# A mixture-of-experts layer: 65 to 96 tokens in four column tiles for every matmul of an expert, and the expert's form chosen by a kind made on VectorE

## The diff under test

Experts of 65 to 96 tokens use four column tiles in the 512-wide up step and in the whole down projection too. The down result then lies in two layouts: columns 0 to 767 of a token group in its own tile, columns 768 to 1023 in the fourth tile. Three small copies move the latter to `y[.., 4, ..]`, and the scatter of the one-tile forms (96 and 128) makes two matmuls instead of one for its last two feature tiles, with masks (`M.form`) that zero whichever source doesn't apply. The number of tokens is turned into a kind (0 for 96, 1 for 64, 2 for 128, 3 for 256) on VectorE, and the forms are laid out in that order.

```diff
         M.hk = sb("hk", [P, NT, D])
-        M.count = sb("count", [1, NE + 1], mybir.dt.int32)
+        M.kind = sb("kind", [1, NE + 1], mybir.dt.int32)
+        M.form = sb("form", [P, 2, NE])
         phase_route(K, A, M)
...
         rows = sb("rows", [NE, 2, L])
+        kind = sb("kind", [1, 4, NE + 1])
         with nc.Block() as block:
...
                 for r in range(NT):
-                    mm = pe.matmul(K.ps[0:1, 3, 2 * NE:3 * NE + 1], K.a("ones")[:, 0:1], M.member[:, r, :],
+                    mm = pe.matmul(K.ps[:, 3, 2 * NE:3 * NE + 1], K.a("ones"), M.member[:, r, :],
                                    start=(r == 0), stop=(r == NT - 1))
...
                 dve.wait_ge(s("numbers"), 1)
-                dve.tensor_copy(M.count[:], K.ps[0:1, 3, 2 * NE:3 * NE + 1])
+                dve.tensor_copy(kind[:, 3, :], K.ps[0:1, 3, 2 * NE:3 * NE + 1])
+                dve.tensor_scalar(M.form[:, 0, :], K.ps[:, 3, 2 * NE:3 * NE], 96.5, None, ALU.is_gt)
+                dve.tensor_scalar(M.form[:, 1, :], K.ps[:, 3, 2 * NE:3 * NE], 96.5, None, ALU.is_lt)
                 dve.tensor_copy(M.rank[:, :, 0:NE], K.ps[:, 3, 0:NT * NE].rearrange("p (t e) -> p t e", t=NT))\
                     .then_inc(s("rank"), 1)
+                dve.wait_ge(s("rank"), 1)
+                number = kind[:, 3, :]
+                dve.tensor_scalar(kind[:, 0, :], number, 64.0, None, ALU.is_le)
+                dve.tensor_scalar(kind[:, 1, :], number, 128.0, None, ALU.is_gt)
+                link(dve.tensor_scalar(kind[:, 2, :], number, 96.0, 2.0, ALU.is_gt, ALU.mult))
+                link(dve.tensor_tensor(kind[:, 0, :], kind[:, 0, :], kind[:, 1, :], ALU.add))
+                dve.tensor_tensor(M.kind[:], kind[:, 0, :], kind[:, 2, :], ALU.add)
                 for x in range(NE):
...
         pick_in = sb("pick_in", [P, NT, L])
-        pick_out = sb("pick_out", [P, 3, L])
+        pick_out = sb("pick_out", [P, 5, L])
         xg = sb("xg", [P, KT, L])
-        y = sb("y", [P, 4, 512])
+        y = sb("y", [P, 5, 512])
 
...
                                     took(mm)
-                            elif N == 96 and w_ == 1024:
+                            elif N == 96:
+                                cw = w_ // 4
                                 for i in range(12):
                                     c, t = i // 3, i % 3
-                                    r, j = i // 4, i % 4
-                                    mm = pe.matmul(K.ps[32 * j:32 * j + 32, 4 + r // 2, (r % 2) * 256:(r % 2 + 1) * 256],
-                                                   xg[:, k, 32 * t:32 * t + 32], w[:, kk, 256 * c:256 * (c + 1)],
-                                                   start=(first and r % 2 == 0), stop=last, skip_group_check=True)
+                                    j, a = i % 4, i // 4 * cw
+                                    mm = pe.matmul(K.ps[32 * j:32 * j + 32, 4 + a // 512, a % 512:a % 512 + cw],
+                                                   xg[:, k, 32 * t:32 * t + 32], w[:, kk, cw * c:cw * (c + 1)],
+                                                   start=(first and a % 512 == 0), stop=last, skip_group_check=True)
                                     took(mm)
...
                             starts = [q * P for q in range(w_ // 2 // P)]
-                        elif N == 96 and w_ == 1024:
-                            starts = [q * P for q in range(6)]
+                        elif N == 96:
+                            starts = [q * P for q in range(3 * w_ // 4 // P)]
                         else:
...
                                     took(mm)
-                            elif N == 96 and w_ == 1024:
-                                for half in range(2):
-                                    for t in range(3):
-                                        i = q // 2 * 3 + t
-                                        c0 = i // 4 * 256 + q % 2 * P + i % 4 * 32
-                                        mm = pe.matmul(K.ps[32 * t:32 * t + 32, half, :], src[:, 0, c0:c0 + 32],
-                                                       w[:, q % CT, half * 512:(half + 1) * 512], start=first, stop=last,
-                                                       skip_group_check=True)
+                            elif N == 96:
+                                per = nq // 4
+                                for r in range(3):
+                                    for j in range(4):
+                                        t, c = (j, r) if j < 3 else (r, 3)
+                                        i = q // per * 3 + t
+                                        c0 = (i // 4 * per + q % per) * P + i % 4 * 32
+                                        mm = pe.matmul(K.ps[32 * j:32 * j + 32, r // 2, (r % 2) * 256:(r % 2 + 1) * 256],
+                                                       src[:, 0, c0:c0 + 32], w[:, q % CT, c * 256:(c + 1) * 256],
+                                                       start=(first and r % 2 == 0), stop=last, skip_group_check=True)
                                         took(mm)
...
                                            pick_out[64 * j:64 * j + 64, 2, :], start=True, stop=True)
+                        elif tiles == 1 and f >= 6:
+                            pe.matmul(o, y[:, 1, f % 4 * P:(f % 4 + 1) * P], pick_out[:, 3, :],
+                                      start=True, stop=False)
+                            mm = pe.matmul(o, y[0:96, 4, (f - 6) * P:(f - 5) * P], pick_out[0:96, 4, :],
+                                           start=False, stop=True)
                         else:
...
 
-                def by_count(tokens, step, sizes):
+                def by_kind(kind, step, sizes):
...
                     if len(sizes) == 1:
-                        step(sizes[0])
+                        step(sizes[0][1])
                         return
-                    with pe.If(tokens < sizes[0] + 1):
-                        step(sizes[0])
+                    with pe.If(kind < sizes[0][0] + 1):
+                        step(sizes[0][1])
                     with pe.Else():
-                        by_count(tokens, step, sizes[1:])
+                        by_kind(kind, step, sizes[1:])
 
...
                 with turns(nc, pe, NE) as e:
-                    tokens = pe.value_load(M.count[0:1, bass.ds(e, 1)], min_val=0, max_val=L)
-                    by_count(tokens, lambda N: expert(e, N), EXPERT_SIZES)
+                    kind = pe.value_load(M.kind[0:1, bass.ds(e, 1)], min_val=0, max_val=3)
+                    by_kind(kind, lambda N: expert(e, N), list(enumerate(EXPERT_KINDS)))
                     pe.wait_ge(s("pick_in"), e + 2)
                     pe.wait_ge(s("evB"), e * NS + NS)
-                    next_tokens = pe.value_load(M.count[0:1, bass.ds(e + 1, 1)], min_val=0, max_val=L)
-                    by_count(next_tokens, lambda N: gather(e + 1, N, m0 + PER - 1), [P, L])
+                    next_kind = pe.value_load(M.kind[0:1, bass.ds(e + 1, 1)], min_val=0, max_val=3)
+                    by_kind(next_kind, lambda N: gather(e + 1, N, m0 + PER - 1), [(2, P), (3, L)])
                     pe.wait_ge(s("y_act"), e * 2 + 2)
...
                     pe.wait_ge(s("pick_out"), e + 1)
-                    by_count(tokens, lambda N: scatter(e, N), [N for N in EXPERT_SIZES if N != 96])
+                    by_kind(kind, lambda N: scatter(e, N), [(0, P), (1, 64), (2, P), (3, L)])
 
...
                     act.wait_ge(s("down"), e + 1)
-                    for b in (0, 2):
-                        act.activation(y[:, b, :], K.ps[:, b, :], ACT.Copy).then_inc(s("y_act"), 1)
+                    act.activation(y[:, 0, :], K.ps[:, 0, :], ACT.Copy).then_inc(s("y_act"), 1)
+                    for t in range(2):
+                        act.activation(y[32 * t:32 * t + 32, 4, 0:256], K.ps[96:128, 0, 256 * t:256 * (t + 1)], ACT.Copy)
+                    act.activation(y[:, 2, :], K.ps[:, 2, :], ACT.Copy).then_inc(s("y_act"), 1)
                     take_tokens(e + 1)
...
                                                      op0=ALU.is_equal, op1=ALU.mult)
+                    x.then_inc(s("picked"), 1)
+                    dve.wait_ge(s("picked"), e + 1)
+                    for t in range(2):
+                        x = dve.tensor_scalar(pick_out[:, 3 + t, :], pick_out[:, 0, :], M.form[:, t, bass.ds(e, 1)], None,
+                                              ALU.mult)
                     x.then_inc(s("pick_out"), 1)
...
                     dve.wait_ge(s("down"), e + 1)
-                    for b in (1, 3):
-                        dve.tensor_copy(y[:, b, :], K.ps[:, b, :]).then_inc(s("y_dve"), 1)
+                    dve.tensor_copy(y[:, 1, :], K.ps[:, 1, :]).then_inc(s("y_dve"), 1)
+                    dve.tensor_copy(y[64:96, 4, 0:256], K.ps[96:128, 1, 0:256])
+                    dve.tensor_copy(y[:, 3, :], K.ps[:, 3, :]).then_inc(s("y_dve"), 1)
                     take_tokens(e + 1)
...
 
```

(2 more changed lines are left out.)

## What the kernel has to compute

```python
def moe_swiglu(h, router, w1, w3, w2):
    b, s_len, d = h.shape
    ht = h.reshape(-1, d)
    logits = (ht @ router).astype(jnp.float32)
    top_val, top_idx = lax.top_k(logits, TOP_K)
    gates = jax.nn.softmax(top_val, axis=-1)
    combine = jnp.sum(jax.nn.one_hot(top_idx, N_EXPERTS, dtype=jnp.float32) * gates[..., None], axis=1)
    out = jnp.zeros_like(ht)
    for e in range(N_EXPERTS):
        out = out + combine[:, e:e + 1].astype(ht.dtype) * swiglu(ht, w1[e], w3[e], w2[e])
    return out.reshape(b, s_len, d)
```

## Baseline

| what | before |
|---|---|
| median of 3 runs | 2366.25 us (2362.29 to 2368.12) |
| profiled execution, its own time | 2363.97 us |
| its span in the profile | 2362.2 us |
| granted TensorE clock, mean | 0.957 |
| PE busy | 2120.8 us (90%) |
| PEld (weight loads, beside PE) busy | 1397.2 us (59%) |
| DVE busy | 685.8 us (29%) |
| ACT busy | 456.7 us (19%) |
| DMA packets | 559.86 MB, mean 237 GB/s |

### Profiler output for the unedited kernel

How to read it: one execution, slowest core, us unless ns; L and a number is a source line. 1 busy time by engine, 2 the same in 40 slices (tenths; PEclk the granted TensorE clock), 3 DMA queues, 4 the chain that set the end, 5 groups by cost and what they waited for, 6 DMA issues and landing times. The chain is left out here.

```text
span 2362.2 us, 32354 instructions
## 1 busy us (share of the span) xinstructions
PE 2120.8 (90%) x13656; PEld 1397.2 (59%) x13657; DVE 685.8 (29%) x1232; ACT 456.7 (19%) x930; POOL 0.2 (0%) x4
## 2 busy tenths in 40 slices
PE   5898899989978998999997879997898899789997
PEld 2687688867865443444432325432444787578886
DVE  1574324326632111020121211121212564631112
ACT  1132100012322111111121211121212314610001
POOL 0000000000000000000000000000000000000000
PEclk7999999989996999999999999999999799999999
DMA  8654467736331985877989999989997183024440
GB/s 323 216 195 147 178 247 284 252 97 215 122 118 66 359 314 191 299 271 291 335 296 405 409 406 365 343 295 405 376 357 249 72 293 117 1 90 146 157 160 18
DMA packets 221670, 559.86 MB, mean 237 GB/s; under 512 B 12752, under 2 KB 111824, under 8 KB 212048
## 3 DMA queue, kind: packets, MB, share of 16 engines
q1 hardware_dynamic: 214528, 547.26, 63.9%
q10 hardware_dynamic: 6992, 10.33, 1.3%
HBM read 556.50 MB, written 1.05 MB: 236 GB/s over the span
## 5 line engine op out<-in xcount | busy, mean ns | idle before, releaser
L1333 PE MATMUL ps<-hT,ring 128*128 128x256 f32 x1408 | 316.9, 384 | 21.5 <-PEq L443 13.7
L1333 PEld LDWEIGHTS ps<-hT,ring 128*128 128x128 f32 x1408 | 269.9, 193 | 64.8 <-issue 16.1
L1689 PE MATMUL ps<-ring,experts_xg 128*32 128x256 f32 x4608 | 269.8, 387 | 19.5 <-ACT experts_u L1851 8.2
L1893 DVE TENSOR_TENSOR experts_h<-experts_h,experts_u 128x1024 f32<-128x1024 f32 (+1 forms) x64 | 67.0, 1088 | 648.7 <-ACT experts_h L1854 648.7
L1689 PEld LDWEIGHTS ps<-ring,experts_xg 128*32 128x32 f32 x4608 | 156.0, 112 | 127.2 <-issue 30.7
L1682 PE MATMUL ps<-ring,experts_xg 128*64 128x512 f32 (+1 forms) x768 | 159.1, 551 | 39.1 <-DMA ring<-in_moe_w 26.0
L1746 PE MATMUL ps<-ring,experts_hT 128*32 128x512 f32 x1152 | 170.0, 593 | 0.0
L1696 PE MATMUL ps<-ring,experts_xg 128*128 128x512 f32 x352 | 160.5, 609 | 9.4 <-issue 6.2
L1346 PE MATMUL ps<-ffn_h,ring 128*128 128x256 f32 x704 | 159.1, 379 | 0.0
L647 PE MATMUL ps<-hT,ring 128*128 128x256 f32 (+1 forms) x704 | 143.0, 390 | 9.7 <-PEq L443 6.8
L1346 PEld LDWEIGHTS ps<-ffn_h,ring 128*128 128x128 f32 x704 | 133.7, 190 | 18.1
(11 more groups left out here) (413 smaller groups left out, 2185.9 us busy)
## 6 DMA issues: line engine op xcount, KB each, us to landing
ring<-in_moe_w SPq DMA_DIRECT2D x336, 1024.0 KB, 6.4
ring<-in_ada_w SPq DMA_DIRECT2D x48, 1024.0 KB, 7.1
ring<-in_w_in SPq DMA_DIRECT2D x33, 1024.0 KB, 7.2
ring<-in_ffn_w SPq DMA_DIRECT2D x33, 1024.0 KB, 10.2
ring<-in_w_ada SPq DMA_DIRECT2D x24, 1024.0 KB, 7.1
ring<-in_w_up SPq DMA_DIRECT2D x22, 1024.0 KB, 5.0
ring<-in_w_out SPq DMA_DIRECT2D x12, 1024.0 KB, 7.0
ring<-in_w_down SPq DMA_DIRECT2D x11, 1024.0 KB, 4.8
```

Of the source, the lines that this page charges most:

```text
L1333: mm = pe.matmul(up(i, j), w[:, k, (i % CT) * P:(i % CT + 1) * P], K.hT[:, k, :], start=(k == 0), stop=(k == KT - 1))
L1689: mm = pe.matmul(K.ps[32 * j:32 * j + 32, 4 + r // 2, (r % 2) * 256:(r % 2 + 1) * 256], xg[:, k, 32 * t:32 * t + 32], w[:, kk, 256 * c:256 ...
L1893: v = dve.tensor_tensor(h[:, T, 0:w_], h[:, T, 0:w_], u_sb[:, T, 0:w_], ALU.mult)
```

## On the chip

Run time went up by 0.58%.

The changed kernel takes 2379.33 us (median of 5 runs, 2374.35 to 2383.74) against 2366.25 us before: a ratio of 1.0058, 95% interval 1.0038 to 1.0078.

A forecast was written before the change was run, and what follows sets the result against it. Experts of up to 64 tokens were taken to wait for weights, those of 65 to 96 to be bound by TensorE. Gains of 45 and 4 us, less 3, gave the forecast of 2322 us, between 2309 and 2341.

The forecast's parts named there:

- 45 us from the down projection and the scatter: Four 65-to-96-token experts: 28 tiles each lose about 0.44 us, 12.3 us, less 0.9 us for scatter matmuls; 45 us in all.
- 4 from the 512-wide step: 512-wide up step of 65-to-96-token experts, called the doubtful term: a gain counted as no more than 1 us an expert.
- 3 for emptier rings: Weight DMA rings less full when a 64-token expert follows: about 3 us taken off the gain.
- reordering move waits for instructions: New order of the forms in code: claimed to shift waits for instructions by only a few us.
- 1.32 was forecast: Down projection of 65-to-96-token experts: 1.32 us a contraction tile, as in the four-column-tile up projection, where it took 1.76.
- 0.9 forecast: Scatter: two more 256-wide matmuls of about 0.45 us, costing 0.9 us, in the 128-token expert too.
- 0.81 us I had put as its floor: 512-wide step, each k: 24 matmuls behind weight loads busy 34 ns a record need 0.81 us, where it took 0.89.
- the forecast's sum, without the scatter: One 65-to-96-token expert: 12.3 us from the down projection and no more than 1 us from the 512-wide step.
- The strongest way to the other side: Slower outcome, about 2375 us: short matmuls not overlapping their loads, plus code further off; chance of slower 0.03.
- The first half: 512-wide step: short matmuls and loads don't overlap, over 1.3 us a k, 7 us lost an expert, 28 in all.
- The second half: Instruction fetch: code further off costs another 26 us.
- The chance of 0.93 for faster: Whole kernel: chance 0.93 of being faster, against 0.04 for the same and 0.03 for slower.

## Afterwards

### Why the prediction was wrong

The forecast was 2322 us, faster by 44; the kernel takes 2379.33 us, slower by 13. The forecast's own terms, 45 us from the down projection and the scatter, 4 from the 512-wide step, less 3 for emptier rings, add up to 46 and 2320 us.

**The main cause is the order in which the forms lie in TensorE's code.** This is the step that failed: the forecast had reordering move waits for instructions "by a few us". It costs 37.5 us: with the new arithmetic and the forms back in the order 64, 96, 128, 256 the kernel takes 2341.9 us, and the new order with all of the old arithmetic takes 2403.5 us against 2365.9. In the traces it is the jump from the end of an expert's form to the gather that all forms share: after an expert of up to 64 tokens it takes 0.2 us with that form first and 6.1 us with it second, TensorE idles for 5.4 us, and between two such experts it idles for another 6.6 us at the next head.

The idle time costs more than itself, by the clock. With the forms in the new order the gather behind the 5.4 us wait takes 6.0 us for 3.8, its records without a gap: its first 20 ran at a granted clock of 0.50 (1.2 GHz), the last 12 at 1.00 (2.4 GHz). The two up projections after the 6.6 us wait took 10.10 and 8.78 us for 7.09 each, at 0.70 and 0.81. Over the before, the after and the five variants, all 28 gathers in the loop behind a wait of over 5 us had such a stretch, and none of the 28 others. The forecast had no term for it; in the profile of the changed kernel it is 14.9 us in the gathers alone.

The code has to be fetched. In the turn of the second of two 64-token experts in a row (1320 to 1425 us before, 1332 to 1440 after) the view of the DMA queues has no packet of instructions with the 64 form first, and five with it second:

```profile
q1 hardware_dynamic: 12120, 42.76, 102.9%
```

```profile
q1 hardware_dynamic: 12024, 42.38, 100.1%
q8 instruction: 5, 0.08, 0.3%
```

The first answer has no other queue. One of the five packets falls within the jump at the end of that turn (1424.3 to 1430.3 us, "q8 instruction: 1, 0.02, 1.1%"). The Trainium skill, "Runtime: NRT & Kernel Launch", section "Instruction fetch mechanics", says that a taken branch to a page outside the current window makes the sequencer fetch it before it can go on. The trace agrees on the stall (6.1 us a jump). That section of the Trainium skill puts the window at two pages of 16 KB, 256 instructions each, beside 128 KiB for TensorE; there the measurement decides against two pages, since a whole turn of head, 64 form, gather and scatter (1316.69 to 1424.81 us before, 863 records of matmuls and loads) ran without a fetch. That it is the number of pieces in one turn that decides is my reading; it foretold that any form put ahead of the 64 form would part them, and with the short 128 form there the jumps took 6.0 us (2400.5 us in all, 12 over the range I had given), while the jump of the 128 form, now first, fell to 0.2 us. Which blocks are kept, and by what rule, stays open. It isn't where the shared code falls in its block: with that code moved by 96 instructions the kernel took 2385.7 us and the jumps 6.05 to 6.27.

**The arithmetic was sized right where it was looked at, and its side effect missed.** In the experts of 65 to 96 tokens a contraction tile of the down projection took 1.30 us, four of them 5.18 us from start to start, where 1.32 was forecast; the scatter took 0.86 us more (0.9 forecast). One of the eight k of the 512-wide step took 0.70 us where its code came in time, less than the 0.81 us I had put as its floor from the busy time of the weight loads. For one expert the forecast's sum, without the scatter, was 13.3 us, and the third of these experts became 13.1 us shorter between first up and last down projection. That they agree is in part luck: waits of 3.5 us in and behind the 512-wide step, which the forecast didn't have, offset faster products.

But with the old order the whole new arithmetic brought 24.0 us (2341.9 for 2365.9), not 45. This is the second step that failed: the forecast took the end of an expert as it was. Before, the last matmuls were 512 columns wide, and when the sequencer came to the jump TensorE still had 7.1 us of work queued, more than the 3.6 us of the jump. The new last matmuls are short, the lead is 1.5 us, the jump takes 5.9 to 6.4 us, and TensorE idles for 5.6 to 6.2 us after each of these four experts. With the old order and the last four down tiles in the old wide form the same jump took 6.0 us behind a lead of 7.1, the waits were gone, and the kernel took 2324.4 us, 17.4 us less; its last products went to the places of the old layout, so that its result isn't the reference's and it prices the tail only. Why this jump lasts longer after the new form (5.4 to 6.5 us over all runs) than after the old (3.4 to 4.7) was not settled.

**The strongest way to the other side came near in number, by luck.** It reached 2375 us with 28 us for short matmuls that don't overlap with their weight loads (over 1.3 us a k in the 512-wide step) and 26 us for code further off. The first half is wrong: 96 records of matmuls took 2.80 us, 0.70 us a k, beside loads whose records last 110 ns each, so they do overlap. The second half was real and too small: the order alone is 37.5 us, and the waits behind the short tails come on top. The chance of 0.93 for faster left this no room. Idle time that ends with "issue" was 14.5 us over the experts before, and became 66.1 us.

The copies and masks on VectorE and ScalarE cost little: from the norm's sum to the first gather it took 48.9 us for 48.4, and no scatter shows a wait of TensorE before it. No run took them out alone.

### What to carry to other kernels

Where a loop chooses between long unrolled forms, their order in the code is a tuning parameter of its own: here it was worth 37.5 us, more than the arithmetic it came with. Put next to the loop's head the form whose turns have the least work to hide a fetch behind, and change order and arithmetic in separate steps. Before making the last matmuls of a form short, look at what the sequencer does next: a jump of 3.4 to 6.0 us was free behind 7.1 us of queued work, and one of 6.2 us cost nearly all of itself behind 1.5 us. Count the low clock after such a wait as well, about 2 us for each gather here. And where a product takes longer than before, look at its granted clock before looking for a cause in the code.

### What the runs showed of the hardware that I had not expected

- The jump at the end of a form took TensorE's sequencer about 0.2 us or 3.4 to 6.5 us, with the weight stream running beside it, and nothing in between (56 jumps in seven profiles).
- After waits of 5.2 to 6.2 us before a gather the granted clock was at the lower of its two levels for 2.8 to 6.2 us of the gather, in 28 cases of 28; with no wait or at most 0.12 us it stayed at the upper one, in 28 of 28.
- Straight code can run dry as well. The 512-wide step in four column tiles leaves 192 records of loads and matmuls in 2.80 us, and in or right behind it TensorE had waits that end with "issue", 0.8 to 1.1 us four times and 2.5 to 3.0 us three times. The same section of the Trainium skill calls the cost of crossing a 16 KB boundary mostly hidden; in the 256-column stretches of this form the trace agrees (192 matmuls' records and as many loads in 10.54 us, with no wait), in the 128-column ones not.
- Four column tiles of 32 x 128 columns ran at 0.70 us a k, close to three quarters of the whole-tile form's 0.89: weight loads whose records last 110 ns each didn't hold them up.
